# A hybrid attention and delta-rule block on eight cores: the order of its projections, its decay mask and its gates rearranged

## The diff under test

- All 21 conv thirds come first (f5 to f7, then f0 to f3). The attention values follow as five *tile* jobs, one for each 128 tokens, with 512 output columns each: the tokens are now the stationary side, so the result lies by tokens, and ACT evicts it straight into `va_tok` with a scale per token. The "va" stages are gone.
- In the first part the gate matmuls leave the loop over feature blocks and come after the sums of squares; DVE makes four adds within the loop in place of six in two bursts, PE sums four blocks in place of two; `rstd` is made in halves.
- The decay mask: ACT's queue loads a table of masks into `aT_all` (2 MB), and one POOL transfer adds the decay rows of all heads to it on the way (`accum_op`). ACT's exponential takes a bias that holds the other factors, and "prep" becomes two multiplications for each head.
- The diagonal blocks are copied by four POOL transfers a head.
- Silus are grouped into fewer stages. The inverse starts in step 18, with 9 solve stages.
- "n32" waits for the inverse itself, not for POOL's spread; `w_` is evicted by ACT; all lo parts are DVE's.
- One gate job comes ahead of attention. Gates and z use tanh as they leave PSUM, with 0.5 (1 + tanh) folded into the products behind. The maximum of the scores is taken in the instruction that adds the bias.

The diff, cut to its core:

```diff
-    for f in range(PAIRS):
+    for f in range(B_HEADS):
         held("conv", f, THIRDS)
-        held("value", f, THIRDS[1:])
+    for t in range(WINDOW // P):
+        span = (OLD + t * P, OLD + (t + 1) * P)
+        jobs.append(Job("tile", [(n + k // 2, k % 2, k) for k in range(KT)], span, t))
+    n += KT // 2
...
+    steps = [[(j, i) for i in range(KT)] for j in range(FIRST_JOBS, TILE_JOBS[0])]
+    for b in range(HALF):
+        for some in (TILE_JOBS[:3], TILE_JOBS[3:]):
+            steps.append([(j, i) for j in some for i in (2 * b, 2 * b + 1)])
...
+    gates = [(j, i) for j in range(Z_JOB + 1, len(JOBS)) for i in range(KT)]
+    for u in range(LAST_STEPS):
+        steps.append(gates[KT * u // LAST_STEPS:KT * (u + 1) // LAST_STEPS])
+    gates = gates[KT:]
...
-LO_BY_DVE = [n < N_WIDE + KT // 2 or n >= FIRST_LATE or n % 2 == 1 for n in range(N_BLOCKS)]
...
-SOLVES = 12
+SOLVES = 9
...
+TOK_STEPS = (7, 9, 12, 14)
+INVERSE0 = 18
+LEVELS0 = INVERSE0 + SOLVES + 2
...
+    for n, step in enumerate((6, 6, 11, 11, 17, 17, 19, 22)):
+        put(step, "silu", n)
...
-        SQUARES_BY_DVE = (2, 5)
-
-        SQUARE_SUMS = (((0, 1, 2), (2, 3, 3), (0, 2, 3)), ((4, 5, 4), (6, 7, 6), (4, 6, 6)))
+        SQUARES_BY_DVE = (3, 5)
+        SQUARE_SUMS = {3: (0, 1, 2), 4: (2, 3, 3), 5: (0, 2, 3), 6: (4, 5, 4)}
...
+                        sp.wait_ge(u32_ready, ROUNDS)
...
-                        load_gc(0)
-                        load_gc(1)
-                    if name == "kk":
-                        pool.wait_ge(gcb_loaded[n % 2], 16 * (n // 2 + 1))
-                        g.tensor_tensor(gcb[n % 2][:, :, :], gcb[n % 2][:, :, :],
-                                        decay_mask.unsqueeze(1).to_broadcast([P, TILES, P]), ALU.add).then_inc(dtmp_made, 1)
-                    if name == "diag" and n + 2 < B_HEADS:
+                        pool.wait_ge(masks_loaded, 16)
+                        src = gc_rows.rearrange("m i -> (m i)").unsqueeze(0).to_broadcast([P, MATS * P])
+                        pool.dma_start(aT_all[:, :, :].rearrange("p m i -> p (m i)"), src, accum_op=ALU.add, max_dma_last_dim=8192
+                                       ).then_inc(gc_loaded, 16)
+                    if name == "diag":
                         pool.wait_ge(aT_made, n + 1)
-                        load_gc(n + 2)
+                        for q in range(4):
+                            pool.dma_start(Lc[quarter(q), n::B_HEADS, :], aT_all[quarter(q), n::B_HEADS, quarter(q)]
+                                           ).then_inc(diag_made[n], 16)
...
+            act.dma_start(aT_all[:, :, :].rearrange("p (a m) i -> p a (m i)", m=MASKS),
+                          masks_d.unsqueeze(1).to_broadcast([P, MATS // MASKS, MASKS * P])).then_inc(masks_loaded, 16)
             act.wait_ge(sum_ready, 1)
-            A(rstd[:, :], pair_b[:, :], ACT.Ln, bias=eps_col, scale=1.0 / D)
-            act.drain()
-            A(rstd[:, :], rstd[:, :], ACT.Exp, scale=-0.5).then_inc(rstd_made, 1)
-
-            def silu(f):
-
-                act.wait_ge(conv_made, CONV_FEATURES.index(f) + 1)
+            for c in range(2):
+                A(rstd[:, half_of(c)], pair_b[:, half_of(c)], ACT.Ln, bias=eps_col, scale=1.0 / D)
+                act.drain()
+                A(rstd[:, half_of(c)], rstd[:, half_of(c)], ACT.Exp, scale=-0.5).then_inc(rstd_made, 1)
...
+                if job.kind == "tile":
+                    A(va_tok[:, c, :], bank_of(j), ACT.Copy, scale=rstd_cols[:, 8 * c:8 * c + 1]).then_inc(emptied_act, 1)
+                elif job.kind == "z":
+                    A(z_sb[:, :], bank_of(j), ACT.Copy, scale=rstd_own).then_inc(emptied_act, 1)
                 else:
-                    A(gate_sb[:, half_of(c - 1)], bank_of(j), ACT.Copy, scale=rstd_own[:, 0:1]
-                      ).then_inc(emptied_act, 1)
+                    table("exp_and_others")
+                    A(gate_sb[:, half_of(c - 1)], bank_of(j), ACT.Tanh, scale=half_own[:, 0:1]).then_inc(emptied_act, 1)
...
-                        act.wait_ge(dtmp_made, n + 1)
+                        act.wait_ge(gc_loaded, 16)
+                        act.wait_ge(kdec_made, n + 1)
                         for t in range(TILES):
-                            decayed = gcb[n % 2][:, t, :] if t < TILES - 1 else dec7[:, n, :]
-                            last = A(decayed, gcb[n % 2][:, t, :], ACT.Exp, bias=col(neg_gc, t, n))
+                            m = t * B_HEADS + n
+                            decayed = aT_all[:, m, :] if t < TILES - 1 else dec7[:, n, :]
+                            last = A(decayed, aT_all[:, m, :], ACT.Exp, bias=col(c_e, t, n))
                         last.then_inc(dec_made, 1)
-                    if name == "diag":
-
-                        act.wait_ge(aT_made, n + 1)
-                        for q in range(4):
-                            last = A(Lc[quarter(q), n::B_HEADS, :], aT_all[quarter(q), n::B_HEADS, quarter(q)], ACT.Copy)
-                        last.then_inc(diag_made, 1)
...
+                    if name == "tr":
+                        act.wait_ge(tr_ready, n + 1)
+                        A(w_[:, :, :], state_ps, ACT.Copy).then_inc(w_made, 1)
...
-            table("sigmoid_and_others")
-            act.drain()
-            for c in (2, 3, 0, 1):
-                A(gate_sb[:, half_of(c)], gate_sb[:, half_of(c)], ACT.Sigmoid).then_inc(gate_made, 1)
...
+                if k in SQUARE_SUMS:
+                    a, b, by_act = SQUARE_SUMS[k]
+                    dve.drain()
+                    dve.wait_ge(sq_act, by_act)
+                    TTs(sq[a][:, :], sq[a][:, :], sq[b][:, :], ALU.add).then_inc(sq_added, 1)
...
-                elif job.kind == "value":
-                    if f:
-                        dve.wait_ge(va_ready, 2 * f)
-                    TTs(va_f[:, window(job.tokens)], src, norm, ALU.mult).then_inc(emptied_dve, 1)
...
-                STT(sc[h % 2][:, :], pair_a[:, 0:WINDOW], A_DIM ** -0.5, bias[:, h, :], ALU.mult, ALU.add
-                    ).then_inc(sc_read, 1)
-                dve.drain()
-                V.tensor_reduce(nmax[:, h % 2:h % 2 + 1], sc[h % 2][:, :], AX.X, ALU.max, negate=True).then_inc(max_made, 1)
+                V.tensor_tensor_reduce(sc[h % 2][:, :], pair_a[:, 0:WINDOW], bias[:, h, :], -1.0, 3e38, ALU.add, ALU.min,
+                                       nmax[:, h % 2:h % 2 + 1]).then_inc(max_made, 1)
...
+                        olds = aT_all[:, n:n + (TILES - 1) * B_HEADS:B_HEADS, :]
+                        TTs(olds, kk_ps[:, 0:TILES - 1, :], olds, ALU.mult)
+                        TTs(aT_all[:, (TILES - 1) * B_HEADS + n, :], kk_ps[:, TILES - 1, :], dec7[:, n, :], ALU.mult
+                            ).then_inc(aT_made, 1)
...
-                        dve.wait_ge(diag_made, B_HEADS)
+                        for h in range(B_HEADS):
+                            dve.wait_ge(diag_made[h], 64)
...
-                dve.wait_ge(gate_made, c + 1)
-                TTs(prod[c][:, :], acc[c][:, :], gate_sb[:, half_of(2 + c)], ALU.mult).then_inc(merge_read, 1)
+                emptied(dve, len(JOBS) - 1)
+                STT(prod[c][:, :], gate_sb[:, half_of(2 + c)], 1.0, acc[c][:, :], ALU.add, ALU.mult).then_inc(merge_read, 1)
...
-                if k == 0:
-                    pe.wait_ge(wg_made, 1)
-                gates(k, 0)
                 pe.wait_ge(h_lo_made, 2 * k + 2)
                 for j in range(FIRST_JOBS):
                     piece(j, k, FIRST_LO)
-                last = gates(k, 1)
+                if k == 5:
+                    add_sums(0, 3, 0)
+                if k == 6:
+                    add_sums(4, 4, 0)
+            add_sums(6, 4, 5)
+            add_sums(7, 4, 6)
+            pe.wait_ge(wg_made, 1)
+            for k in range(KT):
+                for a in range(2):
+                    last = gates(k, a)
             last.then_inc(g8_ready, 1)
-
-            for half in range(2):
-                for n, k in ((3, 0), (6, 4)):
-                    pe.wait_ge(sq_added, n)
-                    last = mm(pair_b[:, half_of(half)], first_ones[:, :], sq[k][:, half_of(half)], start=(k == 0), stop=(k == 4))
-            last.then_inc(sum_ready, 1)
...
-                        pe.wait_ge(spread_made, n + 1)
+                        pe.wait_ge(inv_made, 1)
...
-                            emptied(pe, FOUR_BANKS - 1)
+                            emptied(pe, TILE_JOBS[3])
```

More of the change, by code:

```diff
@@ L80, in early_jobs @@
     for c in range(5):
-        jobs.append(Job("z" if c == 0 else "gate", [(n + k // 2, k % 2, k) for k in range(KT)], None, c))
+        jobs.append(Job("z" if c == 0 else "gate", [(n + k // 2, k % 2, k) for k in range(KT)], (OWN, S), c))
         n += KT // 2
@@ L88 @@
 FIRST_MID = JOBS[Z_JOB].pieces[0][0]
+TILE_JOBS = [j for j, job in enumerate(JOBS) if job.kind == "tile"]
+FIRST_OWN = TILE_JOBS[-1] + 1
 def late_jobs(first):
@@ L187, in weights_before @@
     if last is None and n >= FIRST_MID:
```

(33 more changed lines are left out.)

281 lines of the change are left out of this document (120 added, 161 removed).

## What the kernel has to compute

```python
h = rmsnorm(x, g_mix[i])
proj = h @ w_in[i]              # attention q|k|v, conv q|k|v, z, beta, decay, gates a|b
y_a = chunked_band_attention(q_a, k_a, v_a, rel_bias[i])   # 8 heads of 64, band of 9 chunks of 64
c = jax.nn.silu(causal_depthwise_conv(conv_in, conv_w[i])) # 4 taps, 12 groups of 128 features
beta = jax.nn.sigmoid(beta_raw)
g = -jnp.exp(a_log[i]) * jax.nn.softplus(decay_raw + dt_bias[i])
# per head and chunk: gc = cumsum(g); A = strict lower part of beta * (k k^T) * exp(gc_i - gc_j)
# solve (I + A) [u | wk] = [beta v | beta exp(gc) k]; then a recursion over the chunks
o_b = gated_delta_rule(q_b, k_b, v_b, g, beta)             # q and k are L2-normed; 4 heads of 128
o_b = rmsnorm(o_b, w_onorm[i]) * jax.nn.silu(z)
merged = sigmoid(gate_a) * (y_a @ w_branch_a[i]) + sigmoid(gate_b) * (y_b @ w_branch_b[i])
x = x + merged @ w_out[i]
```

## The kernel as it stood

| | |
|---|---|
| median of 3 runs | 527.18 us (526.62 to 527.47) |
| profiled execution: span of the slowest core (5) | 523.1 us |
| spans of the 8 cores | 519.0 to 523.1 us |
| mean granted TensorE clock of the cores | 0.909 to 0.926 |
| PE / DVE / ACT / POOL busy | 455.9 / 369.0 / 273.5 / 58.0 us |
| PE's share of the span | 87% |
| moved by DMA | 83.88 MB, mean 160 GB/s |

### Profiler output for the unedited kernel

One profiled execution on the slowest core, in us unless ns is written; L12 is line 12 of the kernel. 1 busy time (PEld: TensorE's weight loads), 2 busy tenths in 40 slices (PEclk: granted clock), 3 DMA queues, 4 the chain that ended last, 5 costly groups with the idle time before them and its releaser, 6 DMA issues.

```text
span 523.1 us, 7544 instructions; the slowest of 8 cores (519.0 to 523.1 us)
## 1 busy us (share of the span) xinstructions
PE 455.9 (87%) x2844; PEld 401.1 (77%) x2844; DVE 369.0 (71%) x561; ACT 273.5 (52%) x481; POOL 58.0 (11%) x50
## 2 busy tenths in 40 slices
PE   3989899679596989999879769999789899999993
PEld 3969899679596979998779637777567688888882
DVE  3978578856888733376666676556698898878893
ACT  4934377684211135321013654768458867657666
POOL 0000112300000441000000063335000000000000
PEclk9999999979888878999798978999899988888897
DMA  8721143311111110533524656456889999999911
GB/s 244 229 72 50 43 103 59 80 42 41 41 40 42 40 43 2 195 122 99 174 78 160 219 180 216 132 207 249 278 248 304 294 318 343 340 313 341 335 58 40
DMA packets 22980, 83.88 MB, mean 160 GB/s; under 512 B 2560, under 2 KB 2848, under 8 KB 22816
## 3 DMA queue, kind: packets, MB, share of 16 engines
q1 hardware_dynamic: 21312, 76.43, 45.2%
q10 hardware_dynamic: 1056, 4.87, 3.0%
q0 software_dynamic: 576, 2.10, 2.1%
HBM read 82.84 MB, written 0.54 MB: 159 GB/s over the span
## 4 chain that ended last, share of the span: by engine, by line
PE 55%; DVE 22%; ACT 10%; issue 4%; DMA 4%; DVEq 2%; ACTq 1%; POOL 0%; SPq 0%
PE acc L1594 14%; PE acc L1392 10%; PE pair_b L1594 6%; PE acc L1378 5%; DVE kvb L1056 4%; PE one L1429 3%; DVE w L572 3%; PE pair_a L1392 3%; DVE kvb L1053 2%; PE pair_a L1446 2%; PE acc L1386 2%; DMA x_sb<-x_t 2%; ACT L715 2%; DMA gcb<-gc_rows 2%; DVE sq L1024 1%
## 5 line engine op out<-in xcount | busy, mean ns | idle before, releaser
L1392 PE MATMUL acc<-h_new,w 128*128 128x320 f32 x520 | 92.4, 333 | 6.1 <-DVE w L572 6.1
L568 ACT ACTIVATE w<-raw 128x1024 fp32r<-128x1024 f32 x66 | 67.3, 1052 | 51.6 <-PE acc L1392 22.4
L1392 PEld LDWEIGHTS acc<-h_new,w 128*128 128x128 f32 x520 | 84.9, 206 | 6.7 <-DVE w L572 6.5
L572 DVE TENSOR_TENSOR w<-raw,w 128x1024 fp32r<-128x1024 f32 x60 | 73.2, 1244 | 6.4 <-ACT w L568 6.4
L572 DVE TENSOR_TENSOR wl<-raw,wl 128x1024 fp32r<-128x1024 f32 x54 | 63.2, 1220 | 3.3 <-ACT wl L568 3.3
L1594 PE MATMUL acc<-wl,hT 128*128 128x512 f32 x204 | 53.4, 416 | 0.1
L568 ACT ACTIVATE wl<-raw 128x1024 fp32r<-128x1024 f32 x54 | 53.2, 1053 | 0.1
L1594 PEld LDWEIGHTS acc<-wl,hT 128*128 128x128 f32 x204 | 41.2, 204 | 9.5 <-DVE wl L572 0.5
L1392 PE MATMUL pair_a<-h_new,w 128*128 128x320 f32 x232 | 39.0, 321 | 0.0
L715 ACT ACT_TABLE_LOAD x19 | 24.4, 1283 | 25.5 <-DVE kvb L1056 20.5
L1392 PEld LDWEIGHTS pair_a<-h_new,w 128*128 128x128 f32 x232 | 36.2, 197 | 0.0
(11 more groups left out here) (264 smaller groups left out, 836.6 us busy)
## 6 DMA issues: line engine op xcount, KB each, us to landing
raw<-blocks SPq DMA_DIRECT2D x136, 512.0 KB, 7.1
x_sb<-x_t SPq DMA_DIRECT2D x8, 512.0 KB, 11.2
bias<-bias ACTq DMA_DIRECT2D x4, 640.0 KB, 5.0
gcb<-gc_rows POOLq DMA_DIRECT2D x4, 512.0 KB, 8.1
gains<-gains ACTq DMA_DIRECT2D x1, 1536.0 KB, 8.9
x_res<-x_own ACTq DMA_DIRECT2D x1, 512.0 KB, 3.8
out<-out_sb SPq DMA_DIRECT2D x2, 256.0 KB, 2.4
consts<-consts SPq DMA_DIRECT2D x1, 324.0 KB, 15.1
```

The lines of the kernel that those rows point to most:

```text
L568: nc.scalar.activation(w_part(n, 0), raw_block(n), ACT.Copy).then_inc(hi_made, 1)
L572: engine.tensor_tensor(w_part(n, 1), raw_block(n), w_part(n, 0).bitcast(f32), ALU.subtract).then_inc(lo_dve if LO_BY_DVE[n] else lo_pool, 1)
L1392: last = mm(bank_of(j)[:, :job.width], w_part(n, a)[:, part * P:(part + 1) * P], h, start=(first and a + b == 0), stop=(end and a == 1))
```

## A guess before measuring

It took PE's work plus waits set by PE's order and DVE's queue as the bound. Terms -14.7 - 3.1 - 5.2 + 1 - 2.5 + 1.5 = -23.0 gave span 500.1, with 4.1 around it 504 us; range 492 to 524.

## On the chip

Change in run time: -5.1%.

The changed kernel takes 500.66 us (median of 4 runs, 500.06 to 503.62) beside 527.33 of the kernel before on the same chip: ratio 0.9486, 95% interval 0.9432 to 0.954. Its profiled execution took 500.45 us with a span of 498.3 (core 5, again the slowest). The forecast was 504 us.

The account below looks back on a forecast made before the run.

Parts of the forecast that it names:

- First part: Gates behind the squares' sums take 8.3 us and push the first conv third from 35.9 to 42.3, +6.4 us.
- four sums of 2.84 / 6 = 0.47 us (1.9): In the first part, PE's four sums of squares after the last feature take 1.9 us and end at 34.0.
- +1.5: First part: idle gaps between features may lower PE's granted clock, taken as +1.5 us between bounds 0 and 6.5.
- The accumulating transfer: Decay mask: the 2 MB adding transfer takes 19.2 us, issued near 69.0, and costs +1.3 us.
- Rivals 1 and 3: Accumulating transfer at half the plain rate, 516 us, chance 0.13; at three plain passes or more, 530 us, chance 0.13.
- Diagonal blocks: Four POOL transfers a head in place of ACT's copies land up to 1.4 us late for the inverse: +1.
- Inverse and values: Up to the levels: inverse starts at 133.4, PE waits about 5 us for it, value waits go: -14.7 us.
- Own products, recursion, z: z's 3.1 us waits for lo parts go, the recursion's two 3.0 us waits stay: -3.1 us.
- rival 2: The recursion becomes DVE's: eight lo parts wait 3.0 us each, +18, 522 us, chance 0.08.
- Attention: The 5.2 us wait for a POOL lo part goes as DVE makes the lo parts: -5.2 us.
- Merge: Sigmoids and their table load ahead of yT go, -2.5 us; DVE's load of lo parts there adds +1.
- Behind the merge: Everything behind the merge is unchanged: 0 us.

Follow-up runs that it names:

- e2: The changed kernel with the gate matmuls alone put back into the loop over feature blocks: 510.21 us beside 530.63 of the kernel before.
- e1: The changed kernel with the first part of the kernel before (gates in the loop, two bursts of adds, two sums): 509.27 us beside 530.63 of the kernel before.
- e5: e1 with bd_rows multiplied ahead of the last of the three first evictions, not behind the taps: 489.46 us, ratio 0.9301 to the kernel before.
- e3: The changed kernel with the POOL transfer of the decay rows made plain, without accumulation, and a constant bias in the exponential: spans 493.7 us.
- e10: The changed kernel with the levels waiting for POOL's copies of the inverse again: 514.87 us beside 533.05 of the kernel before.
- e11: The changed kernel with the five value tiles evicted by DVE, behind its solves, and not by ACT: 507.22 us beside 533.05 of the kernel before.
- e7: The changed kernel with 22 unread products of 512 columns where PE waits for the inverse: 496.27 us, ratio 0.941 to the kernel before.
- e6: The changed kernel with due lo parts made ahead of conv_q's eviction and taps on DVE: 494.52 us, ratio 0.9395 to the kernel before.
- e12: The changed kernel with bias and maximum of the scores in two DVE instructions again: 509.3 us beside 533.05 of the kernel before.
- e4: The changed kernel with every second lo part of z and the gates made by POOL again: 507.6 us beside 530.63 of the kernel before.
- e9: The changed kernel with four sigmoids and their table load ahead of the merge again, z keeping tanh: 510.93 us beside 533.05 of the kernel before.

## Review

### Why the prediction came out as it did

The forecast was 3.3 us too high, 504 for 500.66: 1.8 of it in the span (500.1 for 498.3), the rest because 2.2 us lie around the span of the profiled execution and not 4.1. But the terms were off on both sides: -11.4, +2.3, -10.3, -3.4 and -2.0 make the -24.8 that the span fell by, where the forecast had -13.2, -3.1, -5.2, -1.5 and 0. That the total came so near is luck. On core 5, term by term:

- **First part: failed.** The first conv third, forecast at 42.3, came at 48.4. PE's timeline in the changed kernel, beside the earlier trace rows:

```profile
28.98 3.38 PE L1388 MATMUL pair_b<-sq,first_ones 128*128 128x512 f32 x4 [0.36 <-DVE sq L1024]
...
33.60 1.88 PE L1388 MATMUL pair_b<-sq,first_ones 128*128 128x512 f32 x4
...
36.72 3.60 PE L1388 MATMUL pair_b<-sq,first_ones 128*128 128x512 f32 x8
39.76 0.74 PE L1379 MATMUL one<-h_old,wg 128*128 128x384 f32 x1
...
48.42 4.35 PE L1372 MATMUL pair_a<-h_old,w 128*128 128x384 f32 x24
```

  Core 1, with the clock at 1.00, has for the first of these rows:

```profile
28.80 1.98 PE L1388 MATMUL pair_b<-sq,first_ones 128*128 128x512 f32 x4 [1.23 <-DVE sq L1024]
```

  The step that failed is "four sums of 2.84 / 6 = 0.47 us (1.9)". Each of the four blocks takes two products, one for each half of the tokens, and each of these shows as two matmul records: 16 records, not four. Eight stand at the end (3.6 us) and eight more in the loop, 3.38 and 1.88 us, which the prediction left out; behind them PE no longer keeps up with DVE, whose last h part came at 32.9. The clock makes 3.38 of core 1's 1.98, so the +1.5 for it was about right here and nothing on the four cores that kept 1.00. The gates' row of 8.3 was right (8.2 between e2 and the changed kernel). And 3.4 us of the 6.1 that the third came late on core 5 is its first tile of x (first product at 11.7, in the kernel before at 8.3); the medians of the cores give 10.9 for the change, 10.1 of it from the first product on.
- **What bd_rows does was not seen.** The prediction followed the gates, but not "rows", which went behind the taps. The late gates hid it; e1 and e2 show what it costs without that cover: a wait of 5.6 us, and 7.3 us of the span from e1 to e5.
- **The accumulating transfer: 19.2 taken for 16.1, and the +1.3 was 0.** It was issued at 76.3 (forecast 69.0) and landed at 92.4, 5.4 us after ACT was free:

```profile
92.49 2.16 ACT L828 ACTIVATE aT_all<-aT_all,c_e 128x128 f32<-128x128 f32 x7 [5.40 <-DMA aT_all<-gc_rows]
```

  DVE and PE had cover for it: in e3 ACT still waits 2.7 us there, PE's wait for the prepared head is 1.6 in both, and so is "to inverse" 92.3. That 16.1 is also the plain bound is chance, since e3's plain transfer took 12.3, faster than the earlier trace rows gave when scaled to 2 MB; whether its longer rows do that was not tried. The rule of the Trainium skill (Collectives: The Full Stack, The bandwidth ceiling: the fold count and why AG ≠ RS ≠ AR), stated of a ReduceScatter, that an add halves the rate by its two reads, is not borne out at this size on this path: 1.31 times, not 2. Rivals 1 and 3 fall with it.
- **Diagonal blocks:** 2.3 us each, landed ahead of the inverse, whose start was set by the taps. The +1 was 0.
- **Inverse and values: -13.2 (-14.7 and the clock's +1.5) became -11.4** (195.0 to 183.6). PE's wait for the inverse is 5.6 us, as forecast (5); the inverse started 7.3 us late (140.7 for 133.4), but takes 42.9 us and not the 44.6 + 2.3 allowed, which took 4.0 of that back. The levels' freedom from POOL's copies is shown by e10 (4.8 us on the path). That ACT's evictions free the values from the solves is at most 1.9 us by e11, so most of the 11.3 us of waits went with the new order.
- **Own products, recursion, z: failed.** -3.1 became +2.3. From that point to score 0 it was 104.9 us before, 110.5 with the 5.6 of a gate job that then stood behind it; after, it is 112.8 to the end of gate job 0, the 1.3 us of score 0 taken out. The prediction expected PE to wait 5 us for the inverse and priced the wait alone. e7 prices what hangs on it, the lower clock behind: 5.3 us, about the whole of the miss. z's waits went (3.1 to 1.1). The recursion did not become DVE's, so rival 2 fell; it was PE's with two waits for lo parts, which e6 takes away, though 4.1 us of waits for DVE's R come then.
- **Attention: -5.2 became -10.3**, by the same cut (52.7 us to 42.4). The prediction priced the wait for POOL's lo part and not the clock behind it. In the kernel before:

```profile
305.60:310.70 5.10, 0.03 (x1) 0.00 (x0) 5.01 (x5) 1.07 (x3) 1.94 (x1) 0.75 0.26 92
310.70:318.40 7.70, 7.61 (x16) 4.83 (x17) 3.44 (x5) 3.82 (x6) 2.40 (x1) 0.50 0.38 136
```

  The wait is 5.1 us, and half of the 7.7 us at 0.50 makes another 3.9 (an estimate); with 0.9 for the maximum by e12 that is 9.9 of the 10.3. But e4 brings POOL's lo parts back and costs only 2.6, with a wait of 1.9: what else keeps the wait short in the changed kernel, the gate job that now lies ahead of attention or the rest of the order, was not tried apart and stays open.
- **Merge: -2.5 + 1 became -3.4.** The wait for yT fell from 3.1 to 1.3, but the sigmoids alone are not the reason: e9 brings them back and it stays 1.3. The +1 for DVE's load was near, for e4 gives those lo parts to POOL and the merge gets 0.8 shorter. Both together were not tried, so what shortened the merge stays open.
- **Behind the merge: 0 became -2.0.** The kernel before and the changed one from the first output product on (the last row of the first fence answers to it):

```profile
377.00:523.10 146.10, 132.94 (x546) 107.18 (x546) 118.96 (x128) 102.74 (x138) 0.00 (x0) 0.87 0.82 265
```

  PE's clock there rose from 0.87 to 0.97 and the time fell by only 1.4%, with DMA busy 0.82 and 0.86. So little of that part hangs on PE's clock; that its weights bound it is likely and was not tried. And the 2.0 is hardly larger than the 1.3 to 1.9 by which the profiled execution of the kernel before lies above its others, so no gain is shown there.

### What to carry to other kernels

A step that fills gaps costs nothing where it is and its full length where it is moved to: look for the idle time that a moved block used, and for what else starts only when its result is there (here one small product, hidden until the gates went back). A wait of 5 us or more on TensorE cost more than its length here, for what came behind it ran at the lower clock; filling it with work that nobody reads paid. A sum can come out right while most of its terms do not, so check a prediction event by event.

### What the runs showed of the hardware

- Behind 5.6 us in which PE stood, its granted clock was 0.50 for at least 6.4 us; with 22 unread products in that gap it was 1.00, and the kernel was 5.7 us shorter. In the kernel before it was 0.50 for 7.7 us behind a wait of 5.1. Sixteen products of 8 columns took 3.55 us behind a wait of 5.66 us and 1.92 behind one of 0.30.
- A product of 128 x 512 on plain float32 operands (the sums of squares) shows as two matmul records of 0.45 to 0.47 us each.
- A 2 MB broadcast transfer from POOL's queue took 12.3 us plain (11.3 to 13.3 over the cores) and 16.1 us with an addition on the way (15.2 to 16.8).
